# Attention of a transformer trunk: inverse on ScalarE, numerators read in PSUM, a new pair one turn later, and squares of the output blocks on VectorE

## What was changed

ScalarE reads the denominators in bank 5 and forms their inverse as exp(-ln(x)); VectorE multiplies by it straight from bank 4. Bank 5 comes free with the logarithm, bank 4 with the product. The first value products of each pair after the first move one turn back; four more fills stand in their place, and four fewer follow. For that the ring of `pt` grows from 4 to 6 buffers (from step 16 on), one of them in the tails of two weight slots. The squares of the output blocks of tiles 0 to 2 go to VectorE, which reads the block from PSUM and its copy, and then frees the bank; tile 3's stay on GpSimd. A wait of GpSimd for VectorE's product in the adds of tiles 0 and 1 is dropped.

```diff
@@ -177,7 +177,14 @@
 
 TABLES = {0: (1, ("q", 0, 3), ("k", 1), ("k", 2), ("k", 3), ("q", 1, 3), ("q", 2, 3)),
           2: (2, ("q", 0, 3), ("q", 1, 3), ("k", 2), ("k", 3), ("q", 2, 3))}
-PN = 4
+PN = 6
+
+def pbuf(i):
+    return i % 4 if i < 16 else i % PN
+
+def pbuf_before(i):
+    past = [k for k in range(max(0, i - 12), i) if pbuf(k) == pbuf(i)]
+    return past[-1] if past else None
 LOOPS = 256
 RATE = {0: (2.75, 1.9), 2: (2.45, 1.9)}
 
@@ -475,11 +482,13 @@
         self.sgk = self.sb("sink", a0 + 28672, 512, F32)
         self.den = self.sb("den", a0 + 28672, 512, F32)
         self.convT = self.sb("convT", e0, 4 * S, BF16)
-        self.P = [self.sb("pt", e0 + 16384 + k * 2048, 1024, BF16) for k in range(PN)]
+        self.P = [self.sb("pt", o, 1024, BF16)[:, :].rearrange("p (g c) -> p g c", g=2)
+                  for o in [e0 + 16384 + k * 2048 for k in range(4)] + [p0 + 8224]]
+        ring = self.sb("pr", woff, NSLOT * SLOTB // 2, BF16)
+        self.P.append(ring[:, :].rearrange("p (k c) -> p k c", k=NSLOT)[:, 0:2, 2048:2560])
         self.rsq = [self.sb("rsq", e0 + 24576 + k * 1024, 512, BF16) for k in range(2)]
         self.at = [self.sb("at", t0 + k * 2048, 512, F32) for k in range(8)]
         self.z = self.sb("z", p0, S + 2, F32)
-        self.num = self.sb("num", p0 + 8224, 512, F32)
         self.sq8 = [self.sb("sq8", p0 + k * 1024, 512, BF16) for k in range(8)]
         ev_hi = [self.sb("evh", hoff + k * HW * 2 + 2048, 512, F32) for k in range(8)]
         ev_3 = [self.sb("ev3", e0 + 16384 + k * 2048, 512, F32) for k in range(4)]
@@ -927,7 +936,7 @@
             self.take([b], (li,) + it)
             for c in range(NCH):
                 if kind == "s1":
-                    pe.wait_ge(self.pool_done, ("sqo", li, tt, c))
+                    pe.wait_ge(self.sqo_by(tt), ("sqo", li, tt, c))
                     src = self.sq8[c][:, :]
                 else:
                     pe.wait_ge(self.pool_done, ("sqx", li, tt, c))
@@ -938,6 +947,10 @@
             ins.then_inc(self.mm_done.h, self.mm_done.mark((li,) + it))
             self.ev_note(it)
             yield
+
+    def sqo_by(self, tt):
+
+        return self.pool_done if tt == 3 else self.vec_done
 
     def sq0_by(self, tt, c):
 
@@ -1051,19 +1064,20 @@
             qt, j, kc = steps[i]
             pe.wait_ge(self.act_done, ("P", li, i + 1))
             if kc == 0:
-                self.take([4, 5], ("pv", li, qt, j))
+                self.take([4], ("pv", li, qt, j))
+                self.take([5], ("pv5", li, qt, j))
             if i in (0, 4, 8, 12):
                 pe.wait_ge(self.act_done, ("vT", li, i // 4))
             for k in (kc, kc + 1):
-                pt = self.P[(i + k - kc) % PN]
+                pt = self.P[pbuf(i + k - kc)]
                 for g in range(2):
                     pe.mm(self.bank(4, 512, g * 64, g * 64 + 64), self.vT[:, k * 128 + g * 64:k * 128 + g * 64 + 64],
-                          pt[:, g * 512:g * 512 + 512], k == 0, k == 15)
+                          pt[:, g, :], k == 0, k == 15)
             for k in (kc, kc + 1):
-                pt = self.P[(i + k - kc) % PN]
+                pt = self.P[pbuf(i + k - kc)]
                 for g in range(2):
                     ins = pe.mm(self.bank(5, 512, g * 64, g * 64 + 64), self.ones[:, 0:64],
-                                pt[:, g * 512:g * 512 + 512], k == 0, k == 15)
+                                pt[:, g, :], k == 0, k == 15)
             ins.then_inc(self.mm_done.h, self.mm_done.mark(("PV", li, i), ("PV", li, i + 1)))
             if kc == 14:
                 self.ev_note(("pv", qt, j))
@@ -1095,9 +1109,14 @@
             n = int(credit)
             credit -= n
             if i % 16 == 0 and i:
-
+                n, owed = n + 4, 4
+                back = fills(n)
+            elif i % 16 == 2 and i > 2:
+                n, owed = max(n - owed, 0), max(owed - n, 0)
+                values(i - 2)
                 back = fills(n)
                 values(i)
+                credit -= owed
             else:
                 values(i)
                 back = fills(n)
@@ -1458,6 +1477,19 @@
             tt = key[1]
             ins = act.act(self.vT[:, tt * 512:tt * 512 + 512], bk, AF.Copy)
             ins.then_inc(self.act_done.h, self.act_done.mark(("vT", li, tt), *self.freed(full)))
+        elif kind == "pv":
+            qt, j = key[1], key[2]
+            act.wait_ge(self.mm_done, ("PV", li, (qt * 4 + j) * 16 + 15))
+            n = qt * 4 + j - 1
+            if n < 0:
+                act.wait_ge(self.pool_done, ("ra", li, "k", 3))
+            else:
+                act.wait_ge(self.vec_done, ("att", li, n // 4, n % 4))
+            ins = act.act(self.den[:, :], self.bank(5), AF.Ln)
+            ins.then_inc(self.act_done.h, self.act_done.mark(("lnden", li, qt, j), *self.freed(("pv5", li, qt, j))))
+            act.wait_ge(self.act_done, ("lnden", li, qt, j))
+            ins = act.act(self.den[:, :], self.den[:, :], AF.Exp, scale=-1.0)
+            ins.then_inc(self.act_done.h, self.act_done.mark(("inv", li, qt, j)))
         elif kind in ("s1", "s2"):
             bk = self.bank(self.banks(full)[0])
             act.wait_ge(self.mm_done, full)
@@ -1513,9 +1545,9 @@
             if 0 <= i < LOOPS:
                 bk = self.banks(("S", li, i))
                 act.wait_ge(self.mm_done, ("S", li, i))
-                if i >= PN:
-                    act.wait_ge(self.mm_done, ("PV", li, i - PN))
-                ins = act.act(self.P[i % PN][:, :], self.ps[:, bk[0] * 512:bk[0] * 512 + 1024], AF.Exp,
+                if pbuf_before(i) is not None:
+                    act.wait_ge(self.mm_done, ("PV", li, pbuf_before(i)))
+                ins = act.act(self.P[pbuf(i)], self.ps[:, bk[0] * 512:bk[0] * 512 + 1024].rearrange("p (g c) -> p g c", g=2), AF.Exp,
                               bias=self.cst[:, 1 + li // 2:2 + li // 2], scale=0.125)
                 ins.then_inc(self.act_done.h, self.act_done.mark(("P", li, i), *self.freed(("S", li, i))))
 
@@ -1974,15 +2006,6 @@
                       ("conv", li, c, tt), *self.freed(full))
         elif kind == "pv":
             qt, j = key[1], key[2]
-            dve.wait_ge(self.mm_done, ("PV", li, (qt * 4 + j) * 16 + 15))
-            if qt == 0 and j == 0:
-
-                dve.wait_ge(self.pool_done, ("ra", li, "k", 3))
-            else:
-                n = qt * 4 + j - 1
-                dve.wait_ge(self.vec_done, ("att", li, n // 4, n % 4))
-            self.vdid(dve.copy(self.den[:, :], self.bank(5)), ("den", li, qt, j))
-            self.vdid(dve.copy(self.num[:, :], self.bank(4)), ("num", li, qt, j), *self.freed(("pv", li, qt, j)))
             self.side.add(self.vec_quotient(li, qt, j, self.now))
         elif kind == "o":
             tt, d = key[1], key[2]
@@ -1999,7 +2022,12 @@
                     dve.wait_ge(self.vec_done, ("om", li, 1, 7))
                 if d == 7:
                     dve.wait_ge(self.vec_done, ("h2", li, 1, 7))
-            self.vdid(dve.copy(self.evo[tt][d][:, :], bk), ("evo", li, tt, d), *self.freed(full))
+            self.vdid(dve.copy(self.evo[tt][d][:, :], bk), ("evo", li, tt, d), *(self.freed(full) if tt == 3 else []))
+            if tt < 3:
+                if tt:
+                    dve.wait_ge(self.mm_done, (li, "s1", tt - 1))
+                dve.wait_ge(self.vec_done, ("evo", li, tt, d))
+                self.vdid(dve.two(self.sq8[d][:, :], bk, self.evo[tt][d][:, :], ALU.mult), ("sqo", li, tt, d), *self.freed(full))
         elif kind == "s1":
             self.side.add(self.vec_s1(li, key[1], self.now + 2, 0.5))
         elif kind == "s2":
@@ -2007,16 +2035,11 @@
 
     def vec_quotient(self, li, qt, j, at):
         dve = self.dv
-        last = (qt, j) == (3, 3)
-        for k in range(4):
-            yield from self.side.until(at + (0 if last else 1 + k))
-            dve.wait_ge(self.vec_done, ("den", li, qt, j))
-            a = self.den[:, k * 128:k * 128 + 128]
-            self.vdid(dve.recip(a, a), ("rden", li, qt, j, k))
-        yield from self.side.until(at + (0 if last else 5))
-        dve.wait_ge(self.vec_done, ("rden", li, qt, j, 3))
+        yield from self.side.until(at + (0 if (qt, j) == (3, 3) else 3))
+        dve.wait_ge(self.act_done, ("inv", li, qt, j))
         o = j * S + qt * 512
-        self.vdid(dve.two(self.qT[:, o:o + 512], self.num[:, :], self.den[:, :], ALU.mult), ("att", li, qt, j))
+        self.vdid(dve.two(self.qT[:, o:o + 512], self.bank(4), self.den[:, :], ALU.mult), ("att", li, qt, j),
+                  *self.freed(("pv", li, qt, j)))
 
     def vec_s1(self, li, tt, at, step):
         dve = self.dv
@@ -2025,7 +2048,7 @@
         for d in range(NCH):
             yield from self.side.until(at + step * d)
             dve.wait_ge(self.act_done, ("ro",) + key)
-            dve.wait_ge(self.pool_done, ("sqo", li, tt, d))
+            dve.wait_ge(self.sqo_by(tt), ("sqo", li, tt, d))
```

(12 more changed lines are left out.)

## The computation

```python
def gqa_block_attention(q, k, v):          # 8 query heads, 2 key/value heads, 64 each, 2048 tokens
    s = einsum('bqhgd,bkhd->bhgqk', q, k) * scale
    p = softmax(s, axis=-1)
    return einsum('bhgqk,bkhd->bqhgd', p, v)

def attn_shortconv_mixer(h, w_in, q_g, k_g, conv_w, w_out, tables):
    ...
    attn_out = gqa_block_attention(q, k, v)
    conv_out = gate_b * dwconv3(gate_c * conv_in, conv_w)
    return concatenate([attn_out, conv_out], axis=-1) @ w_out

x = x + rmsnorm(mix, g[1])                 # mix: the mixer's output
y = conv_ffn(rmsnorm(x, g[2]), ...)
x = x + rmsnorm(y, g[3])
```

## Where the time went without the edit

| | before |
|---|---|
| time, median of 3 runs | 3032.43 us (3032.07 to 3064.13) |
| the profiled execution: its own time / its span | 3034.28 us / 3032.7 us |
| granted TensorE clock, mean of the span, 8 cores | 0.977 to 0.981 |
| TensorE matmul busy | 2849.6 us (94%) |
| VectorE / ScalarE / GpSimd busy | 1909.9 / 1694.1 / 1320.7 us |
| chain that ended last, shares | TensorE 69%, VectorE 18%, ScalarE 6%, GpSimd 3%, DMA 2% |
| TensorE busy of each 70 us, 160 to 510 us (attention of layer 0) | 69.08, 69.17, 69.73, 57.81, 61.23 |
| the same, 1630 to 1980 us (attention of layer 2) | 68.54, 68.64, 69.08, 66.16, 63.84 |
| TensorE's longest waits, 1840 to 2050 us | for ScalarE `pt` 3.7, for a weight DMA 3.7, for GpSimd `hT` 3.2, for VectorE `ev` 1.4 us |

### Profiler output for the unedited kernel

The page is one execution under the profiler, slowest core; times in us unless marked ns, Lnnn a source line. Parts: engine busy times, 40 slices in busy tenths (PEclk is TensorE's granted clock), DMA queues, the critical chain, the costliest instruction groups (busy, mean ns, idle before and its releaser), DMA issues.

```text
span 3032.7 us, 44060 instructions; the slowest of 8 cores (3019.4 to 3032.7 us)
## 1 busy us (share of the span) xinstructions
PE 2849.6 (94%) x18520; PEld 1602.7 (53%) x18520; DVE 1909.9 (63%) x2431; ACT 1694.1 (56%) x2209; POOL 1320.7 (44%) x1184
## 2 busy tenths in 40 slices
PE   4999988999999999999978999899999999999998
PEld 1333323666665665666633333256666666566665
DVE  4556655838678584847554565767484867858283
ACT  3677775536555555545446777745455655554343
POOL 4302364617455362525252124575362744635152
PEclk8999999999999999999999999999999999999999
DMA  6211323667566564666612022247574655657685
GB/s 164 44 18 32 63 35 63 107 110 114 96 100 111 87 113 80 109 112 105 114 40 49 11 53 49 42 77 123 98 121 84 113 92 100 109 95 143 108 147 104
DMA packets 74742, 268.12 MB, mean 88 GB/s; under 512 B 7984, under 2 KB 9136, under 8 KB 74544
## 3 DMA queue, kind: packets, MB, share of 16 engines
q0 software_dynamic: 61632, 241.20, 47.6%
q1 hardware_dynamic: 12912, 24.10, 2.6%
HBM read 498.05 MB, written 8.39 MB: 167 GB/s over the span
## 4 chain that ended last, share of the span: by engine, by line
PE 69%; DVE 18%; ACT 6%; POOL 3%; DMA 2%; issue 2%; SPq 0%; DVEq 0%; ACTq 0%; POOLq 0%
PE ps L253 69%; DVE tmp L267 8%; DVE hT L267 3%; DVE at L267 2%; ACT tmp L258 1%; ACT pt L259 1%; DMA xT<-xT 1%; DMA w<-w_up 1%; POOL xT L263 1%; POOL at L263 1%; ACT L259 1%; ACT ps L259 1%; DVE ev L267 1%; ACT ps L258 1%; DVE hf L279 1%
## 5 line engine op out<-in xcount | busy, mean ns | idle before, releaser
L253 PE MATMUL ps<-hT,w 128*128 128x344 bf16 (+3 forms) x9536 | 1537.0, 319 | 40.3 <-DVE tmp L267 10.5
L253 PEld LDWEIGHTS ps<-hT,w 128*128 128x128 bf16 x9536 | 916.3, 98 | 627.6 <-issue 54.9
L267 DVE SCALAR_TENSOR_TENSOR tmp<-ps,prm,tmp 128x682 f32<-128x682 f32 (+4 forms) x1056 | 968.4, 927 | 372.7 <-ACT tmp L258 352.7
L258 ACT ACTIVATE tmp<-ps,prm 128x682 f32<-128x682 f32 (+4 forms) x528 | 436.8, 830 | 603.9 <-PE ps L253 598.5
L253 PE MATMUL ps<-act,w 128*128 128x340 bf16 (+7 forms) x4048 | 624.3, 310 | 19.2 <-DVE act L267 14.9
L259 ACT ACTIVATE pt<-ps,cst 128x1024 bf16<-128x1024 f32 x512 | 539.5, 1112 | 167.7 <-PE ps L253 167.6
L253 PEld LDWEIGHTS ps<-act,w 128*128 128x128 bf16 x4048 | 395.6, 98 | 223.4 <-DVE act L267 16.9
L263 POOL TENSOR_TENSOR act<-tmp,tmp 128x682 bf16<-128x682 f32 (+4 forms) x252 | 413.5, 1641 | 171.0 <-ACT tmp L258 169.5
L299 POOL DMA_DIRECT2D w<-w_up x264 | 152.4, 577 | 438.8 <-PE ps L253 397.2
L258 ACT ACTIVATE sqa<-ps 128x340 bf16<-128x340 f32 (+5 forms) x176 | 80.1, 455 | 355.0 <-PE ps L253 354.9
L258 ACT ACTIVATE tmp<-tmp 128x682 f32<-128x682 f32 (+4 forms) x264 | 201.9, 765 | 27.6 <-DVE tmp L267 27.3
(11 more groups left out here) (122 smaller groups left out, 2327.3 us busy)
## 6 DMA issues: line engine op xcount, KB each, us to landing
w<-w_up POOLq DMA_DIRECT2D x264, 512.0 KB, 5.7
w<-w_dn POOLq DMA_DIRECT2D x92, 704.0 KB, 7.2
w<-w_out POOLq DMA_DIRECT2D x32, 512.0 KB, 5.3
w<-w_in POOLq DMA_DIRECT2D x22, 512.0 KB, 6.6
xT<-xT SPq DMA_DIRECT2D x3, 2048.0 KB, 10.1
cos<-cosT SPq DMA_DIRECT2D x13, 256.0 KB, 3.3
wp<-w_pool POOLq DMA_DIRECT2D x6, 512.0 KB, 6.0
wlate<-w_dn POOLq DMA_DIRECT2D x4, 704.0 KB, 13.9
```

The costliest lines, as they stand in the source:

```text
L253: return self.ride(self.e.matmul(out, lhsT, rhs, start=start, stop=stop), last)
L258: return self.ride(self.e.activation(out=out, in_=in_, func=func, scale=scale), last)
L267: return self.ride(self.e.scalar_tensor_tensor(out=out, in0=in0, scalar=scalar, in1=in1, op0=op0, op1=op1), last)
```

## A guess before measuring

The prediction took TensorE to bound the kernel where the change acts. Gains of about 18 us less added costs of 11 us made it 7 us faster, 3025 us, in a range of 3009 to 3038.

## Timing with the edit

The edit cost 1.6% of the run time.

The changed kernel takes 3087.43 us (median of 4 runs, 3083.45 to 3091.92), the kernel before 3032.25 us (3031.61 to 3064.13) beside it: the ratio is 1.0156, 95% interval 1.0089 to 1.0223. It is 55 us slower by the medians; the forecast was 3025 us, 7 us faster.

A forecast was written before the change was run, and what follows sets the result against it.

The forecast's parts named there:

- VectorE's work: At each pair's end VectorE loses four reciprocals of 0.94 us and two copies of 0.69, 5.1 us.
- the waits for the copy of bank 4: TensorE's waits for this copy, 2.9 us in layer 0 and 1.1 in layer 2, were to go.
- The worst case that it named: Every pair pays 0.6 to 1.3 us on ScalarE, 25 us; half of GpSimd's waits become waits for VectorE: 3041 us.
- Squares on VectorE: First block of tiles 1 and 2 of the output holds its bank until the sums before it end: 1 us lost.
- The waits for GpSimd's squares of x: TensorE's waits for GpSimd's chain, 6.3 us in layer 0 and 3.2 in layer 2, were to go: 9 us gained.
- ScalarE's added 1.3 us a pair: Logarithm and exponential delay the next turn's second scores about 0.6 us; at 0.35 us each over 30 pairs, 10 us lost.
- TensorE as the bound of the middle stretches: In the middle of layer 0's attention TensorE is busy 69.73 of 70 us, so pairs there have next to nothing to give.
- the 5 us to be had from evictions and late weights: TensorE's waits for VectorE's evictions and late weights, about 5 us, were to shrink along with the other waits.

## Review

### Why the prediction was wrong

The forecast was 3025 us, in a range of 3009 to 3038; the kernel took 3087.43 us against 3032.25.

**The main cause.** After the change bank 4 comes free only with VectorE's product, and that product stands behind other work in VectorE's program: evictions, the short convolution's products, the norm's products. TensorE waits 48.4 us for it, in 22 waits, where before it waited 4.1 us for a copy that VectorE made as soon as the pair ended. Moving the product two steps ahead, with nothing else changed, brought 3055.41 us, 20 us over the kernel before, and 14.7 us of such waits; copying the numerators out at once, with the rest of the change kept, left no such wait and brought the loss to 22 to 27 us. Two different edits that both let go of bank 4 early take back some 35 and 30 of the 55 us.

**The step that failed.** The forecast counted VectorE's work (5.1 us less at each pair's end) and wrote off the waits for the copy of bank 4, 4 us, as gone; in their place came 48.4 us of waits for the product, a term that it did not have. It never asked when the product would run. The diff says it: the copy ran at the event, the product three steps later, behind all that the next turn's matmuls bring, and the bank's release moved with it. The deferral of the new pair by one turn gives about 3 us (layer 0's 128 turns took 391 us before), and the queue in front of the product was up to 9.3 us longer than that. The worst case that it named did have waits for VectorE, in order behind squares and products, but only as half of what GpSimd's squares had cost, and ended at 3041 us.

**Squares on VectorE.** The forecast gave them 1 us of loss, for the first block of a tile that holds its bank until the sums before it end. With the squares moved alone on the kernel before, the kernel was some 12 to 20 us slower: TensorE waited 23.7 us for squares that now free the block's bank, and got back 10.7 from GpSimd. This is the same error on another bank: a bank's release was put behind a second instruction of a busy in-order engine. In the whole change this cost is hidden, as TensorE then waits for the product first (2.6 us for squares); with the product's copy restored it shows again, 27.9 us.

**What was right.** The waits for GpSimd's squares of x were to lose 9 us and lost 10.1. ScalarE's added 1.3 us a pair was to cost 10 us, and the waits for exponentials grew by 9.0, 11.8 to 20.8, the longest from 1.0 to 1.8 us; with the squares' half of the change alone they stayed at 12.1. No run took the logarithm and exponential off ScalarE by themselves, so that they are the reason is not shown. TensorE as the bound of the middle stretches was right as well, and is why new waits there add to the time. Of the 5 us to be had from evictions and late weights the evictions' part came: TensorE's waits for copies of output blocks fell by 4.4 us (3.1 and 1.3, both to none); those for weights did not shrink (19.6 us before, 19.1 after).

**The lower clock.** Behind a wait of 4.42 us the next four matmuls took 1.06 us against 0.62, with a granted clock of 0.88 in that stretch of 20 us; the granted clock of 100 to 540 us fell from 0.99 to 0.96. All matmuls of the run together took only 1.4 us more, so this is a small part of the 55 us. No run shows it by itself.

**GpSimd's hold on VectorE.** It is the second cause, and part of the first: it stretches instructions that stand ahead of the one that frees a bank. In the three longest waits for the product, 26 us, the norm's products took 13 us more than 0.74 each, an estimate of its share of the 48.4 us from the trace; in the other 19 waits, 22 us, no VectorE instruction took over 1.7 us. It is also most of what was left when the numerators were copied out at once: 21.3 of 27.9 us of waits for squares then stood behind VectorE products of 7.3 to 10.6 us instead of 0.7. In the kernel before such a product once took 6.55 us, and no wait of TensorE was for it, since the copy had freed bank 4. With 28 of GpSimd's squares of x left out the three longest waits shrank from 26.4 to 23.1 us; with GpSimd's dropped wait put back the loss stayed (ratio 1.0167 against 1.0156).

**What stays open.** With the product moved ahead the kernel is still 20 us slower than before. Its waits for exponentials (9.4 us more), for the product (14.7) and for squares (8.3), less what GpSimd, the copy and the evictions gave back, account for most of it; the earlier product together with the squares back on GpSimd was not tried. No run took all of GpSimd's work out of VectorE's way, so its exact share is open.

### What to carry to other kernels

When a PSUM bank's release moves from a copy to the instruction that uses the data, cost the place of that instruction in its engine's program, not its length: a 0.68 us copy that runs at once can be cheaper than none. Work taken from an engine's total says nothing about when its one critical instruction runs. Put the instruction that frees a bank ahead of the evictions that will arrive meanwhile, even if its engine must wait there a little for its input. Look also at what can stretch the instructions ahead of it: here a product of two SBUF tiles beside a busy GpSimd.

### What the runs showed of the hardware

A VectorE product with two SBUF operands took 6.67 us instead of 0.74 while GpSimd ran six tensor operations end to end: it waited for a gap in GpSimd's work, not for the end of one instruction. The gap at 463.4 us came only when GpSimd itself waited, for this product's result. In one core's trace each of five kernels (before, changed, squares alone, numerators copied, product earlier) there are ten such products of over 5 us, up to 10.55; each ended 0.54 to 0.56 us after an unbroken run of four to nine GpSimd instructions. The Trainium skill's page "SBUF — State Buffer", section "SBUF: two separate sides", has whichever starts first keep the shared ports for its whole instruction while the other fully blocks; here the block did not end with the instruction that had started first but outlived five more, and the measurement decides. The product of 10.55 us was held through nine, though its record begins 0.08 us ahead of the first of them. The product at a pair's end shows the other side (duration min/median/max in ns), before:

```profile
L267 DVE SCALAR_TENSOR_TENSOR qT<-num,den x32: 682/693/6546, 129.9 to 1983.4; 128x512 bf16<-128x512 f32 x32
```

and after, with one operand in PSUM:

```profile
L274 DVE SCALAR_TENSOR_TENSOR qT<-ps,den x32: 673/681/692, 125.5 to 2032.0; 128x512 bf16<-128x512 f32 x32
```

Eleven of these 32 ran while GpSimd did. Read from PSUM, the product was never held up itself, 692 ns at most against 6546; it was only late, because those ahead of it were.
